# A hybrid decoder step on eight cores: each 1 MB weight slab loaded by two transfers of half its columns

**Profiler page.** The page is one execution under the profiler, slowest core; times in us unless marked ns, Lnnn a source line. Parts: engine busy times, 40 slices in busy tenths (PEclk is TensorE's granted clock), DMA queues, the critical chain, the costliest instruction groups (busy, mean ns, idle before and its releaser), DMA issues.

```text
span 817.7 us, 7873 instructions; the slowest of 8 cores (809.8 to 817.7 us)
## 1 busy us (share of the span) xinstructions
PE 663.9 (81%) x2786; PEld 398.6 (49%) x2786; DVE 652.4 (80%) x517; ACT 574.7 (70%) x508; POOL 170.8 (21%) x183
## 2 busy tenths in 40 slices
PE   3999888899999889878867798777787767987675
PEld 2666555655766476444434445443444433543332
DVE  3889989868688898997866768866788666997776
ACT  5658588768678887867776576765668655966565
POOL 4201000162001130000013444234442244011010
PEclk9999999899999978999988898888998889999999
DMA  8999999999999999999999999999999999999994
GB/s 247 344 320 345 337 346 343 332 339 340 305 309 329 336 342 312 338 343 347 341 338 341 348 331 327 344 338 341 330 331 336 334 336 343 311 347 346 344 331 135
DMA packets 39929, 268.40 MB, mean 328 GB/s; under 512 B 5857, under 2 KB 6283, under 8 KB 8231
## 3 DMA queue, kind: packets, MB, share of 16 engines
q1 hardware_dynamic: 38058, 265.00, 95.5%
q0 software_dynamic: 736, 2.36, 0.9%
q10 hardware_dynamic: 1096, 0.53, 0.3%
HBM read 267.22 MB, written 0.65 MB: 328 GB/s over the span
## 4 chain that ended last, share of the span: by engine, by line
PE 24%; DVE 24%; DMA 20%; POOL 13%; ACT 10%; issue 8%; SPq 1%; ACTq 0%; DVEq 0%; POOLq 0%
PE ps L1138 23%; DMA raw<-in_slabs 20%; DVE w_lo L796 19%; ACT w_hi L511 8%; POOL aext L481 7%; POOL conv L494 2%; POOL conv_term L492 1%; POOL aext L482 1%; DVE sum L837 1%; POOL conv L497 1%; DVE aext L837 1%; POOL conv L490 1%; PE ps L1333 0%; DVE xT L796 0%; ACT z_sb L511 0%
## 5 line engine op out<-in xcount | busy, mean ns | idle before, releaser
L796 DVE TENSOR_TENSOR w_lo<-raw,w_hi 128x2048 fp32r<-128x2048 f32 (+2 forms) x254 | 566.3, 2254 | 129.3 <-ACT w_hi L511 128.8
L511 ACT ACTIVATE w_hi<-raw 128x2048 fp32r<-128x2048 f32 (+2 forms) x255 | 468.2, 1867 | 72.0 <-DMA raw<-in_slabs 58.4
L1138 PE MATMUL ps<-w_hi,h_stack 128*84 128x512 f32 x352 | 112.6, 447 | 51.6 <-ACT w_hi L511 46.0
L1138 PE MATMUL ps<-w_lo,h_stack 128*84 128x512 f32 x352 | 112.1, 445 | 13.6 <-DVE w_lo L796 11.5
L481 POOL TENSOR_SCALAR aext<-aext,cst 128x8 f32<-128x8 f32 x11 | 59.8, 5438 | 272.8 <-DVE aext L837 272.8
L1138 PEld LDWEIGHTS ps<-w_hi,h_stack 128*84 128x84 f32 x352 | 58.5, 175 | 85.4 <-issue 61.7
L1138 PEld LDWEIGHTS ps<-w_lo,h_stack 128*84 128x84 f32 x352 | 54.1, 170 | 66.1 <-DVE w_lo L796 45.5
L1138 PE MATMUL ps<-w_lo,h_own 128*84 128x512 f32 (+1 forms) x256 | 72.1, 404 | 9.5 <-DVE w_lo L796 8.8
L1138 PE MATMUL ps<-w_hi,h_own 128*84 128x512 f32 (+1 forms) x256 | 75.9, 420 | 0.0
L1138 PE MATMUL ps<-w_lo,hid_stack 128*84 128x512 f32 (+1 forms) x176 | 51.8, 416 | 20.7 <-DVE w_lo L796 19.7
L1138 PE MATMUL ps<-w_hi,hid_stack 128*84 128x512 f32 (+1 forms) x180 | 50.9, 407 | 6.5 <-ACT w_hi L511 6.5
(11 more groups left out here) (249 smaller groups left out, 686.2 us busy)
## 6 DMA issues: line engine op xcount, KB each, us to landing
raw<-in_slabs SPq DMA_DIRECT2D x246, 1024.0 KB, 12.6
raw<-in_slabs SPq DMA_DIRECT2D x5, 512.0 KB, 16.6
xT<-in_x_all SPq DMA_DIRECT2D x4, 528.0 KB, 12.8
raw<-in_slabs SPq DMA_DIRECT2D x4, 256.0 KB, 16.0
cst<-in_consts SPq DMA_DIRECT2D x1, 418.0 KB, 15.0
x<-in_x_tok SPq DMA_DIRECT2D x1, 336.0 KB
out_y<-x SPq DMA_DIRECT2D x1, 168.0 KB
out_y<-x ACTq DMA_DIRECT2D x1, 168.0 KB
```

Source lines behind the costliest of these rows:

```text
L511: return nc.scalar.activation(out, in_, ACT.Copy, scale=scale)
L796: return nc.vector.tensor_tensor(out, a, b, op)
L1138: return nc.tensor.matmul(out, lhs, rhs, start=start, stop=stop, skip_group_check=True)
```

**Starting point.**

- time, median of 3 runs: 819.22 us (819.03 to 821.38)
- the profiled execution: 819.46 us, span 817.7 us on the slowest core
- spans of the eight cores: 809.8 to 817.7 us
- busy, share of the span: TensorE 81%, VectorE 80%, ScalarE 70%, GpSimd 21%
- queue of SyncE's transfers: 265.00 MB, 95.5% of the 16 DMA engines' span
- all DMA: 268.40 MB, 328 GB/s over the span

**Reference program.**

```python
h = rmsnorm(x, norm_attn_g)
z = h @ w_in                                   # q | c_kv | k_rope | u_pool | gates
q_nope, q_rope = ...; c_kv = rmsnorm(c_kv, kv_norm_g); k_rope = rope(k_rope, pos)
o_attn = attend(q_nope, q_rope, c_kv, k_rope, w_uk, w_uv)       # latent attention, 16 heads
o_pool = pool_mix(u_pool, pool_buf, pos0, w_pool_group, pool_scale)
merged = gates[:, :, 0] * (o_attn @ w_attn_out) + gates[:, :, 1] * (o_pool @ w_pool_out)
x = x + merged @ w_o
z = rmsnorm(x, norm_ffn_g) @ w_up              # 2048 x 11264
a, v = z[..., :D_FF], z[..., D_FF:]
hid = silu(causal_depthwise_conv3(a)) * v
x = x + hid @ w_down                           # 5632 x 2048
y = rmsnorm(x, norm_final_g)
```

**Modification.** Every slab ahead of the last three is loaded by two transfers, one for the left and one for the right half of its columns: 1024 columns, rows of 4 KB instead of 8 KB, 512 KB a transfer (`krope`: two of 256 KB, rows of 2 KB). Both add 16 to the slot's semaphore, and ScalarE waits for 32 a slab. Where the slabs lie in device memory, the ring and all compute are unchanged, and so are the last three slabs.

```diff
@@ -373,8 +373,10 @@
                     for i, at in enumerate(cut(g)):
                         sp.dma_start(raw[slot_of(g)][:, at], slabs[g, :, at]).then_inc(fine_full[g - FINE][i], 16)
                     continue
-                n = slab_columns(g)
-                sp.dma_start(raw[slot_of(g)][:, 0:n], slabs[g, :, 0:n]).then_inc(raw_full[slot_of(g)], 16)
+                for i in range(2):
+                    n = slab_columns(g) // 2
+                    at = slice(i * n, (i + 1) * n)
+                    sp.dma_start(raw[slot_of(g)][:, at], slabs[g, :, at]).then_inc(raw_full[slot_of(g)], 16)
                 if g == X_AT[3]:
                     sp.dma_start(vec[:, KD:], vecs[:, KD:]).then_inc(vec_in, 16)
                 if g == RS_AT:
@@ -527,7 +529,7 @@
             def split_hi(g):
                 s = slot_of(g)
                 if g < FINE:
-                    act.wait_ge(raw_full[s], 16 * (g // RING + 1))
+                    act.wait_ge(raw_full[s], 32 * (g // RING + 1))
```

**Forecast.** The prediction took the slab stream on the DMA engines to bound the kernel. It summed 819.2 us, 1 us for issues at the start and 1 us for rows and completions to about 821 us, range 815 to 840.

**Outcome.** The edit cost 4.1% of the run time.

The changed kernel takes 857.24 us (median of 10 runs, 850.91 to 861.93), beside 824.39 us for the kernel before in the same series (819.03 to 836.99). The ratio is 1.0412, 95% interval 1.0363 to 1.0461: slower by 4.1%. The profiled execution took 853.63 us beside 819.46 us, 34 us more; its cores' spans are 843.9 to 851.8 us, where before they were 809.8 to 817.7, so every core lost time, 27 to 38 us. The granted TensorE clock, 0.912 to 0.930 after and 0.925 to 0.937 before, is not where it went: the two hardly differ, and TensorE is busy 79% of the span, where before it was 81%.

What follows compares the result with a forecast made beforehand.

Steps and rivals of the forecast that it cites:

- the kernel hangs on the stream: Slab loads on the 16 DMA engines: about 3.07 us per 1 MB slab; nothing behind ends earlier unless bytes come faster.
- the second issue: On SyncE: 0.33 us more a slab beside 3.07 us, on a queue mostly waiting; counted 0 us, perhaps 1 at the start.
- the term for rows and completions: On the DMA engines: 128 shorter rows and 16 more completions a slab, perhaps hidden by the memory; 1 us taken.
- The way to a clearly slower kernel: In the slab stream: 4 KB rows move at 329 instead of 343 GB/s, giving 851 us; slower in general had chance 0.42.

**Why the prediction was wrong.**

**The measured outcome.** The change made the kernel 4.1% slower (ratio 1.0412, interval 1.0363 to 1.0461). Two causes show, and the larger one is which addresses each transfer reads. A transfer of the left halves reads 4 KB, skips 4 KB, and so on: pieces of 4 KB at a pitch (from the start of one to the start of the next) of 8 KB. With nothing altered but 4 KB of padding behind each row, so that the pitch is 12 KB, the changed kernel went from 861.68 to 843.86 us, 17.8 us or 2.1% of that chip's 836.31 us. The rest is mainly the shorter row: one transfer a slab of rows of 4 KB, read from two solid blocks, cost 1.4% (1.0113 to 1.0172), and the changed kernel with its halves in solid blocks 1.7% (1.0146 to 1.0193).

**Right: the kernel hangs on the stream.** The prediction said that nothing behind the slab stream can end earlier unless the bytes come faster. The runs bear it out: the DMA engines' share of busy time stayed at 1.00 in the long stretches while their rate fell from 343 and 340 to 329 GB/s, over the whole span it fell from 328 to 315, and the median span went from 813.5 to 845.4 us.

**Right: the second issue is cheap.** The change gives SyncE a second issue for each slab, priced at 0 us, and 1 us at the start. SyncE's issues did get longer than foreseen, a median of 618 ns instead of 328. But going from one transfer to two at the same row length, in solid blocks, moved the time from 832.71 to 834.00 us, and there the median issue was 446 ns. Longer issues need not cost anything either: with one transfer of 512 rows of 2 KB a slab the median issue was 2832 ns, and the engines were idle 20.0 us, as in the kernel before. The few issues of up to 7.3 us in the changed kernel were not isolated; the engines' idle time grew by 4 us.

**Wrong: the term for rows and completions, 1 us.** This is the step that failed: 128 more rows and 16 more completions a slab were put at 1 us in all. It rested on the thought that the memory behind the engines might set the rate and hide the engines' own time per row. The packet records of the kernel before already spoke against it: the median packet of 8 KB takes 309 ns, of 4 KB 159 and of 2 KB 84, so 9 ns are paid for every packet, and engines at a share of 1.00 have little time to hide them in. Eight rows and one completion more on each engine for every slab are 9 x 9 = 81 ns, 19.9 us over 246 slabs. Of these, some 12 to 14 us reached the end in the kernels that had short rows without the 8 KB pitch (1.4 and 1.7% of 828 us); in the trace of the one with two transfers the engines' idle time fell from 20.0 to 15.1 us, so a part was taken up by time in which they had been idle. With one transfer a slab of rows of 2 KB in solid blocks the same rule gives +53 us of packet time (24 x 9 ns x 246), the records show 53.5, and the kernel took 6.2% more (1.0490 to 1.0742). The Trainium skill, DMA: Bandwidth & Descriptors, "Why small descriptors are slow (HBM only)", names a fixed overhead per packet of about 3 cycles on trn2 and finds joining descriptors worthwhile only at 256 bytes and below. A fixed part is there in these runs too, 9 ns (whether it is the same overhead, no run shows), and in a stream that fills the engines it still shows at 4 KB.

**Missing: the addresses.** The prediction counted bytes, rows and transfers, and never asked which addresses one transfer reads; its sum has no term for them, and they cost 17.8 us. At the 8 KB pitch the median packet is no slower, 159 ns. What grows is the time that packets take above their medians, because they are held up: on one chip 174.4 us an engine at a pitch of 8 KB, 161.8 at 12 KB, and the idle time, 25.0 against 18.9 us. The two together, 18.7 us, account for the 18.2 us between the median spans. Rows of 8 KB at a pitch of 16 KB were no slower than before (832.92 beside 836.31 us), and rows of 4 KB at 8 KB in a single transfer cost 6.8% (1.0619 to 1.0731), with issues on SyncE of 368 ns in the median; so neither gaps as such, nor the second transfer, nor long issues explain the loss. One reading fits the sign of every run that changed addresses: pieces that all fall on every second 4 KB of memory load only a part of it at a time. It is an inference from the times; no trace here shows the memory. It also leaves two things unexplained. The single transfer was expected to lose 3.0 to 4.5% by it and lost 6.8%. And the loss does not come evenly: the changed kernel moved 311 GB/s at the 8 KB pitch and 328 at 12 KB between 20 and 100 us, 308 and 330 between 450 and 550 us, but 330 in both between 700 and 780 us. The Trainium skill, DMA: Bandwidth & Descriptors, "Latency and other measured facts", tells of copies that lose rate when their row pitch is a large power of two (164 GB/s at 2 MiB, 103 at 4 MiB), finds the full rate again at 4 MiB with 4 KiB of padding, and calls memory channels hit in step an unverified inference. These runs agree with the remedy, 861.68 to 843.86 us by 4 KB of padding, and show an effect at a pitch as small as 8 KB.

**The way to a clearly slower kernel, priced at 851 us: the cause half right, the size by luck.** It said that rows of 4 KB might move more slowly, took 329 GB/s for them from the last 10 us of the stream (313 GB/s at a share of 0.95), and put 32 us on the whole. Rows of 4 KB do move more slowly, and the changed kernel shows 329 GB/s in its long stretches and a loss of some 34 us. But the source of the rate was one core. In the same 10 us of the same execution the other seven cores moved 108 to 278 GB/s at shares of 0.31 to 0.82, which is 295 to 348 at full share; two of them, cores 2 and 6:

```profile
794.00:804.00 10.00, 8.39 (x33) 4.07 (x31) 8.75 (x7) 7.72 (x8) 0.00 (x0) 1.00 0.82 278
794.00:804.00 10.00, 8.97 (x32) 3.58 (x30) 6.45 (x8) 6.20 (x9) 0.00 (x0) 1.00 0.44 130
```

And a fall from 343 to 329 does not make 32 us here. With the halves in solid blocks the changed kernel moves 331 GB/s in the same long stretches, which by the same sum would be 27 us, and it lost 1.7%, some 14. Before the change the stream did not run at 343 GB/s throughout: between 200 and 300 us the profiled core moved 323, the kernel with solid blocks 331:

```profile
200.00:300.00 100.00, 96.78 (x468) 63.81 (x467) 84.11 (x69) 79.93 (x92) 14.95 (x10) 0.95 0.97 323
```

```profile
200.00:300.00 100.00, 94.54 (x477) 61.94 (x475) 85.63 (x71) 81.21 (x93) 14.43 (x11) 0.98 1.00 331
```

The remaining loss came from the addresses, which this way did not name. Still, the range ended at 840 us, short of a price that the prediction had worked out itself and called quite possible in part.

Not settled: what in the memory makes the 8 KB pitch slow, why only in parts of the stream, and why it costs more in a single transfer than in two.

**What to carry to other kernels.**

Where the DMA engines are at a share of 1.00, every row has a price: divide the packet times of the trace by size, take the fixed part (9 ns here), and multiply by the rows added. That is an upper estimate where the engines still have idle time (19.9 us of packets cost 12 to 14 us here). Before splitting a transfer by columns, ask which addresses each part reads: rows of 4 KB at a pitch of 8 KB cost more here (17.8 us) than the extra rows did, and laying each part out as one block, or padding the pitch to 12 KB, took that back. And before a rate is carried over to the whole stream, read it on all eight cores and in stretches longer than 10 us, and ask at what rate the rest of the stream runs.

**What the runs showed of the hardware that was not expected.**

- Loading a slab as two transfers of 64 partitions each, rows still 8 KB, took 1062.93 us, 30% more than the kernel before (1.2841 to 1.3074; four runs from 1042.27 to 1144.48 us), at 258 GB/s over the span: the median 8 KB packet took 487 ns instead of 309. It was not looked into further. The Trainium skill, SBUF — State Buffer, "Door 1: The DMA port swizzle", says that DMA bandwidth depends on how many of the 16 ports the partitions reach; by its table partitions 0 to 63 reach only the eight even ones. The slower packets fit that; no run here separates it from other causes.
- A packet's time is a fixed part plus its bytes: medians of 9 ns at 4 bytes, 84 at 2 KB, 159 at 4 KB in the traces before and after alike, and 309 at 8 KB in the kernel before.
- The second transfer and the second set of 16 completions of a slab cost about 0.3% (832.71 to 834.00 us).
- The pitch of 8 KB costs its time in some stretches only, as two profiled cores show: 308 instead of 330 GB/s between 450 and 550 us, and 330 in both kernels between 700 and 780 us.
- An issue on SyncE took 328 ns in the median with 128 rows of 8 KB, 368 with 256 rows of 4 KB and 2832 with 512 rows of 2 KB in one transfer.
